# Two more doubled weight slots, mix's last block after the up product, and down slots last in the final pair

**Trace summary.** The page is one execution under the profiler, slowest core; times in us unless marked ns, Lnnn a source line. Parts: engine busy times, 40 slices in busy tenths (PEclk is TensorE's granted clock), DMA queues, the critical chain, the costliest instruction groups (busy, mean ns, idle before and its releaser), DMA issues.

```text
span 643.3 us, 7250 instructions
## 1 busy us (share of the span) xinstructions
PE 606.5 (94%) x2516; PEld 252.6 (39%) x2516; DVE 154.0 (24%) x349; ACT 109.9 (17%) x247; POOL 87.8 (14%) x80
## 2 busy tenths in 40 slices
PE   6997999999997999999999999989998998999997
PEld 3453554553342334333333433333332333333345
DVE  1063664541114021211202121111212121111222
ACT  2046445131110101011010101101010101010131
POOL 3024231011002101011010101101010101001400
PEclk9998999899997999999999999989998999899999
DMA  8899911949999999999999999999999999999001
GB/s 291 318 265 367 393 68 44 382 195 406 421 416 375 370 416 422 421 421 421 420 422 420 421 421 422 419 422 421 421 421 422 420 422 421 420 422 391 28 16 49
DMA packets 37724, 226.02 MB, mean 351 GB/s; under 512 B 5497, under 2 KB 8129, under 8 KB 13132
## 3 DMA queue, kind: packets, MB, share of 16 engines
q1 hardware_dynamic: 32560, 219.43, 84.0%
q10 hardware_dynamic: 2812, 4.34, 2.3%
q0 software_dynamic: 2336, 2.05, 1.2%
HBM read 229.67 MB, written 2.12 MB: 360 GB/s over the span
## 4 chain that ended last, share of the span: by engine, by line
PE 54%; DMA 34%; issue 6%; ACT 2%; DVE 2%; ACTq 1%; POOL 1%; SPq 0%; POOLq 0%; DVEq 0%
DMA ring<-in_w_exp_gate 28%; PE bank L728 23%; PE bank L741 9%; PE bank L768 5%; PE bank L839 4%; PE bank L565 4%; DMA wo_space<-in_w_out 4%; DMA pg_space<-bias_scratch 2%; PE bank L522 1%; PE bank L713 1%; DMA bias_scratch<-qn_space 1%; ACTq L859 1%; PE bank L754 1%; PE bank L546 1%; PE bank L479 1%
## 5 line engine op out<-in xcount | busy, mean ns | idle before, releaser
L728 PE MATMUL bank<-ring,wo_space 128*64 128x512 f32 x960 | 238.7, 610 | 8.6 <-DMA ring<-in_w_exp_gate 8.6
L728 PEld LDWEIGHTS bank<-ring,wo_space 128*64 128x64 f32 x960 | 72.9, 139 | 166.3 <-issue 166.1
L1365 DVE TENSOR_TENSOR xs<-xs,bank 128x512 f32<-128x512 f32 x64 | 43.9, 687 | 137.9 <-PE bank L768 137.9
L768 PE MATMUL bank<-wo_space 128*128 128x512 f32 x128 | 68.7, 643 | 0.0
L741 PE MATMUL bank<-pg_space,wo_space 128*64 128x512 f32 x256 | 56.7, 594 | 3.6 <-issue 3.6
L741 PE MATMUL bank<-ring,wo_space 128*64 128x512 f32 x256 | 56.7, 594 | 3.0 <-issue 2.7
L432 POOL TENSOR_TENSOR wo_space<-zero 128x1024 f32<-128x1024 f32 x15 | 28.8, 1921 | 199.2 <-PE bank L713 187.1
L1014 ACT ACTIVATE wo_space<-bank 128x512 f32<-128x512 f32 x16 | 9.6, 598 | 207.0 <-PE bank L728 207.0
L1369 DVE COPY wo_space<-bank 128x512 f32<-128x512 f32 x16 | 11.1, 692 | 140.1 <-PE bank L741 140.1
L479 PE MATMUL bank<-ring,xo_space 128*128 128x512 f32 x96 | 44.5, 616 | 0.0
L1006 ACT COPY wo_space<-bank 128x512 f32<-128x512 f32 x32 | 18.9, 589 | 139.0 <-PE bank L713 136.1
(11 more groups left out here) (172 smaller groups left out, 411.5 us busy)
## 6 DMA issues: line engine op xcount, KB each, us to landing
ring<-in_w_exp_gate SPq DMA_DIRECT2D x64, 1024.0 KB, 21.5
ring<-in_w_exp_up SPq DMA_DIRECT2D x56, 1024.0 KB, 20.1
ring<-in_w_exp_down SPq DMA_DIRECT2D x32, 1024.0 KB, 15.8
pg_space<-in_w_exp_down SPq DMA_DIRECT2D x32, 1024.0 KB, 17.9
qn_space<-in_w_exp_up SPq DMA_DIRECT2D x8, 1024.0 KB, 19.8
ring<-in_w_in SPq DMA_DIRECT2D x8, 768.0 KB, 14.4
ring<-in_w_ple_gate SPq DMA_DIRECT2D x4, 1024.0 KB, 18.3
pg_space<-bias_scratch ACTq DMA_DIRECT2D x1, 2048.0 KB, 12.6
```

Source lines behind the costliest of these rows:

```text
L728: mm = pe.matmul(bank[e * SLOTS:(e + 1) * SLOTS, 2 + part, :], xTe[:, 4 * half + k, e * SLOTS:(e + 1) * SLOTS], w[e][:, k, :], start=(half ...
L768: pe.matmul(bank[:, 4 * j + n, :], swT[:, j * P:(j + 1) * P], y_sb[:, n * 512:(n + 1) * 512], start=True, stop=True).then_inc(mix_mm, 1)
L1365: V.tensor_tensor(xn, xn, bank[:, 4 * j + n, :], ALU.add).then_inc(mix_added, 1)
```

**Starting point.**

| what | before |
|---|---|
| time, median of three | 647.25 us |
| the profiled execution: time, span | 645.07 us, 643.3 us |
| TensorE (PE) busy, share of the span | 606.5 us, 94% |
| bytes moved by DMA | 226.02 MB, mean 351 GB/s |
| chain that ended last: PE, DMA, issue | 54%, 34%, 6% |
| start of a pair's down products, two pairs in a row | 217.98 and 246.12 us (28.1 us apart) |
| PE's matmuls of L728 that waited for gate slots from DMA | 7 times, 8.6 us, longest 2.6 us |
| the last load of the stream (w_ple_gate), issued after pair 14 has read its slots | from 577.4 us |
| h read for the first gather; products of p's second half | until 134.68 us; 158.57 to 162.27 us |

**Reference program.**

```python
x = x + mix @ w_out[i]
hf = rms_norm(x, ffn_norm[i]).reshape(B * S, D)
x = x + hier_moe(hf, ...)        # per expert: (silu(xb @ w_g[e]) * (xb @ w_u[e])) @ w_d[e], weighted back onto x
gate = jax.nn.sigmoid(rms_norm(x, ple_norm[i]) @ w_ple_gate[i])
x = x + gate * rms_norm(p[i] @ w_ple_proj[i], ple_out_norm[i])
```

**Modification.** Slots 5 and 6 get a second place too: 5 in the space of p's projection weight (w_pp), 6 in that of h. Their first use there, for pair 1, waits for p's products and for the write of h_rows and the first gather. The products of p's second half go from behind pair 0 to between its up product and its transposes, and their banks from 5 and 4 to 6 and 7; the norm of PL is split, and its last part stands inside VectorE's step for pair 1. The last of the four mix blocks goes behind the up product, the transposes of act come ahead of those of the tokens and weights, and ScalarE and VectorE follow that order. For the last pair the load order is 5, 6, 7, 0 to 4, 8 to 11. GpSimd's fetch of rows for pair 2 goes behind its root for p's norm.

```diff
--- before.py
+++ after.py
@@ -68,7 +68,7 @@
     KP = PD // P
     PAIRS = E // 2
     RING = 12
-    TWICE = range(7, RING)
+    TWICE = range(5, RING)
     SLOT = 2048
     ROUNDS_MAX = T // SLOTS
     assert NT == 2 and KD == 8 and IN_W == 1536 and F == 512 and RING * SLOT == 2 * 3 * KD * F
@@ -109,6 +109,8 @@
         one_hot = qh_space[0:BUCKETS + 1, 0, 0:2 * TOEP].rearrange("p (g m) -> p g m", g=2)
         o_sq = [qh_space[:, j, :].rearrange("p (g i t) -> p g i t", g=2, i=4) for j in range(NT)]
         h = qh_space
+        ht_place = qn_space[:, :, :].rearrange("p a c -> p (a c)")
+        h_place = qh_space[:, :, :].rearrange("p a c -> p (a c)")
         kT_space = sb("kT_space", [P, 512])
         kT = kT_space[:, :].rearrange("p (g t) -> p g t", g=2)
         p_sb = kT_space[:, :].rearrange("p (j c) -> p j c", j=NT)
@@ -119,7 +121,8 @@
         gB = sb("gB", [P, D])
 
 
-        w_pp = wo_space[:, 0:2048].rearrange("p (k n) -> p k n", k=KP)
+        w_pp_place = wo_space[:, 0:2048]
+        w_pp = w_pp_place.rearrange("p (k n) -> p k n", k=KP)
         swT = wo_space[:, 2048:2304]
         silu = wo_space[:, 2304:2816]
         act = wo_space[:, 2816:3328]
@@ -233,8 +236,8 @@
         def place(s, odd):
             if s not in TWICE or not odd:
                 return ring[:, s, :]
-            if s == TWICE[0]:
-                return qn_space[:, :, :].rearrange("p a c -> p (a c)")
+            if s < 8:
+                return (w_pp_place, h_place, ht_place)[s - TWICE[0]]
             return pg_space[:, (s - 8) * SLOT:(s - 7) * SLOT]
 
         def slot_of(s, odd):
@@ -265,7 +268,7 @@
         PJ_BANKS = [((1, 2), (0, 6)), ((1, 0), (2, 6))]
 
         GATE = [(0, 0, 512, 6), (0, 512, 512, 7), (1, 0, 512, 1), (1, 512, 256, 5), (1, 768, 256, 2)]
-        PP_BANKS = [(5, 6), (5, 4)]
+        PP_BANKS = [(5, 6), (6, 7)]
         XF_BANKS = [(2, 0), (3, 4)]
         H_BANKS = (0, 6)
 
@@ -297,27 +300,35 @@
             sp.wait_ge(h_ready, 2)
             sp.dma_start(h_rows[0:P, :], h[:, 0, :]).then_inc(h_out, 16)
             sp.wait_ge(pv_mm, 4)
-            for s in TWICE[1:]:
+            for s in range(8, RING):
                 sp.dma_start(place(s, True), expert_slot(1, s)).then_inc(landed(s, True), 16)
             sp.wait_ge(logit_mm, 2)
-            sp.dma_start(place(TWICE[0], True), expert_slot(1, TWICE[0])).then_inc(landed(TWICE[0], True), 16)
+            sp.dma_start(ht_place, expert_slot(1, 7)).then_inc(landed(7, True), 16)
             sp.wait_ge(h_ready, 4)
             sp.dma_start(h_rows[P:2 * P, :], h[:, 1, :]).then_inc(h_out, 16)
             sp.dma_start(gB[:, :], t["ple_out_norm"].partition_broadcast(P).rearrange("q a c -> q (a c)")).then_inc(ple_in, 16)
 
-            def pair_loads(i, pair, odd):
-                for s in (*TWICE, *range(TWICE[0])):
+            sp.wait_ge(h_out, 32)
+            sp.wait_ge(gather_mm, 2)
+            sp.dma_start(h_place, expert_slot(1, 6)).then_inc(landed(6, True), 16)
+
+            def pair_loads(i, pair, odd, slots=(*TWICE, *range(TWICE[0]))):
+                for s in slots:
                     sp.wait_ge(slots_read, RING * (i - (2 if s in TWICE else 1)) + (s + 1))
-                    if s == TWICE[1]:
+                    if s == 8:
                         sp.sem_inc(pair_asked, 1)
                     sp.dma_start(place(s, odd), expert_slot(pair, s)).then_inc(landed(s, odd), 16)
 
             for s in range(TWICE[0]):
                 sp.wait_ge(slots_read, s + 1)
                 sp.dma_start(place(s, True), expert_slot(1, s)).then_inc(landed(s, True), 16)
-            with sp.Fori(0, PAIRS // 2 - 1) as turn:
+            sp.wait_ge(pp_mm, 5)
+            sp.dma_start(w_pp_place, expert_slot(1, 5)).then_inc(landed(5, True), 16)
+            with sp.Fori(0, PAIRS // 2 - 2) as turn:
                 pair_loads(turn * 2 + 2, turn * 2 + 2, False)
                 pair_loads(turn * 2 + 3, turn * 2 + 3, True)
+            pair_loads(PAIRS - 2, PAIRS - 2, False)
+            pair_loads(PAIRS - 1, PAIRS - 1, True, (5, 6, 7, *range(TWICE[0]), 8, 9, 10, 11))
             sp.wait_ge(n_ready, 1)
             more = sp.value_load(n_i[0:1, 3:4], min_val=0, max_val=ROUNDS_MAX - 1)
             with sp.If(more > 0):
@@ -438,9 +449,9 @@
 
             pool.wait_ge(h_out, 32)
             rows_by_slot(0)
-            rows_by_slot(1)
             pool.wait_ge(pp_var, 1)
             pool.tensor_tensor(st[:, 54:56], st[:, 44:46], neghalf[:, 0:2], ALU.pow).then_inc(pp_root, 1)
+            rows_by_slot(1)
             pool.wait_ge(n_ready, 1)
             before_last = pool.value_load(n_i[0:1, 2:3], min_val=PAIRS - 2, max_val=PAIRS * ROUNDS_MAX - 2)
             with pool.Fori(1, before_last) as previous:
@@ -786,19 +797,24 @@
                 if has_next:
                     pe.wait_ge(row_ready, i + 1)
                 gate_or_up(odd, turn, i, 1, 0)
-                if previous is not None:
+                gate_or_up(odd, turn, i, 1, 1)
+                if previous is None:
+                    for n in range(2):
+                        project_p(1, n)
+                else:
                     mix(previous, 1, 1)
-                    pe.wait_ge(mix_added, 4 * previous + 6)
-                gate_or_up(odd, turn, i, 1, 1)
+                    pe.wait_ge(mix_added, 4 * previous + 7)
+                act_transposes(i)
+                if has_next:
+                    slot_transposes(i + 1, 0)
                 if previous is not None:
                     pe.wait_ge(mix_added, 4 * previous + 8)
-                if has_next:
-                    slot_transposes(i + 1, 0)
                 weight_transposes(i)
-                act_transposes(i)
                 if has_next:
                     slot_transposes(i + 1, 1)
-                if previous is not None:
+                if previous is None:
+                    pe.wait_ge(mix_added, 4)
+                else:
                     pe.wait_ge(y0_ready, previous + 1)
                     pe.wait_ge(y1_ready, previous + 1)
                 down(odd, turn, i)
@@ -811,9 +827,6 @@
             gather_first(1)
             pe.wait_ge(pp_out, 3)
             pair_step(None, False, 0, True)
-            pe.wait_ge(swt_ready, 1)
-            for n in range(2):
-                project_p(1, n)
             turns = pe.value_load(n_i[0:1, 1:2], min_val=PAIRS // 2 - 1, max_val=PAIRS * ROUNDS_MAX // 2 - 1)
             before_last = pe.value_load(n_i[0:1, 2:3], min_val=PAIRS - 2, max_val=PAIRS * ROUNDS_MAX - 2)
             n_pairs = pe.value_load(n_i[0:1, 0:1], min_val=PAIRS, max_val=PAIRS * ROUNDS_MAX)
@@ -1012,14 +1025,18 @@
                 if previous is not None:
                     actv.wait_ge(act_ready, previous + 1)
                 ACTF(silu, bank[:, 2, :], ACT.Silu).then_inc(silu_ready, 1)
+                if previous is None:
+                    projected_p(1, 0, pp_out, 1)
+                actv.wait_ge(act_mm, i + 1)
+                actv.copy(actT.rearrange("p m s -> p (m s)"), bank[:, 4, :]).then_inc(actt_ready, 1)
+                if previous is None:
+                    projected_p(1, 1, mix_added, 4)
                 if has_next:
                     tokens_in(i + 1, 0)
-                actv.wait_ge(act_mm, i + 1)
-                actv.copy(actT.rearrange("p m s -> p (m s)"), bank[:, 4, :]).then_inc(actt_ready, 1)
+                actv.wait_ge(swt_mm, i + 1)
+                actv.copy(swT, bank[:, 5, 0:NT * P]).then_inc(swt_ready, 1)
                 if has_next:
                     tokens_in(i + 1, 1)
-                actv.wait_ge(swt_mm, i + 1)
-                actv.copy(swT, bank[:, 5, 0:NT * P]).then_inc(swt_ready, 1)
                 actv.wait_ge(y0_mm, i + 1)
                 actv.copy(y_sb[:, 0:512], bank[:, 6, :]).then_inc(y0_ready, 1)
 
@@ -1038,8 +1055,6 @@
             tokens_in(0, 0)
             tokens_in(0, 1)
             pair_step(None, True)
-            projected_p(1, 0, pp_out, 1)
-            projected_p(1, 1, mix_added, 4)
 
             actv.wait_ge(n_ready, 1)
             n_pairs = actv.value_load(n_i[0:1, 0:1], min_val=PAIRS, max_val=PAIRS * ROUNDS_MAX)
@@ -1391,27 +1406,36 @@
                 if previous is not None:
                     for n in range(2):
                         add_mix(previous, n + 1, 0, n)
-                    for n in range(2):
-                        add_mix(previous, n + 3, 1, n)
+                    add_mix(previous, 3, 1, 0)
+                    if isinstance(previous, int):
+                        normed_p()
                 dve.wait_ge(silu_ready, i + 1)
                 dve.wait_ge(slots_read, RING * i + 8)
                 V.tensor_tensor(act, silu, bank[:, 3, :], ALU.mult).then_inc(act_ready, 1)
+                if previous is not None:
+                    add_mix(previous, 4, 1, 1)
                 if has_next:
                     take_y1(i)
 
+            def p_variances():
+
+                dve.wait_ge(pp_out, 4)
```

(25 more changed lines are left out.)

**Predicted.** Transfers were taken to set the pace in the pair loop, 30 us a pair against 28.1 us of TensorE work. Terms of +1.6 - 0.2 - 1.0 us counted for nothing; leaning to faster, it predicted 646.0 us, range 641.0 to 650.0.

**After the run.** Run time went down by 0.55%.

The changed kernel takes 640.92 us (median of 20 runs, 638.51 to 648.24); the kernel before, over 20 runs beside it, 645.64 us. The ratio is 0.9945, 95% interval 0.9925 to 0.9965: faster by about half a per cent, 3.5 us. The ratio compares the fast executions only; the two medians, over all, lie 4.7 us apart. The profiled execution has a span of 641.1 us (before 643.3 us).

What follows compares the result with a forecast made beforehand.

Steps and rivals of the forecast that it cites:

- The stream sets the pace: Pair loop: transfers at 416 to 422 GB/s need about 30 us for a pair's twelve slots, against 28.1 us of TensorE work.
- the hole at 132 us: Idle transfer time at 132 us (4 GB/s): one new slot's gain and the queue's 2 us behind the other cancel.
- The new slots fill the hole from 204 us on: The transfer dip at 204 to 220 us and the next 8 us should fill, worth 2.5 to 4.3 us.
- this stall's removal: TensorE's wait and slow clock at 196 to 204 us disappear, but TensorE only reaches the transfers sooner.
- The order puts a pair's start two slots, 5 us, later: Seven doubled slots, not five, queue ahead of a pair's gate slots: 5 us later; net, middle pairs 0.7 to 2.5 us later.
- The last pair no longer waits: Final pair, down slots loaded last: no wait for transfers, worth 0.2 us (pair 14 finished 577.4 us, wait ended 577.6 us).
- The mix block fills the 0.70 us: Last two pairs: the last mix block fills the 0.70 us in which TensorE waited for act, about 1 us.
- The strongest other side: Whole kernel: stream kept ahead, the 5 us of order unpaid, about 639.5 us; faster by over 1% given 0.13.

**Why the prediction was right, and which terms were wrong.**

The forecast was 646.0 us (641.0 to 650.0) from 647.25 us, with most of the chance on a change within 1% and a lean to faster. Measured were 640.92 us against 645.64 us, 3.5 us faster (ratio 0.9945, 0.9925 to 0.9965). The verdict, a change within 1%, holds. The sum behind it does not: its terms came to 0.4 us slower, and the verdict holds because 1% leaves room for over 6 us either way.

The main cause of the gain is the final pair's load order together with the shorter TensorE work of a pair. Ratios to the kernel before: load order alone 0.9999 (0.9968 to 1.0030), new mix order with the move of p's products and norm alone 0.9998 (0.9954 to 1.0042), the two together without the new slots 0.9950 (0.9909 to 0.9991), everything but the load order 1.0018 (0.9976 to 1.0060), everything but the new mix order 0.9996 (0.9949 to 1.0044). That the load order is needed, and that it is not enough alone, is clear of the noise; that the new mix order is needed too rests on medians whose intervals just overlap. The traces give the mechanism. The time from the start of pair 14 to the start of pair 15 is the longer of two: the landing of pair 15's gate slots, 30.5 us after pair 14's start in each kernel with the old load order (30.47, 30.48 and 30.49 us), and TensorE's own work on pair 14. The new order takes the first away. The second is then 30.05 us with the old mix order (28.3 us and 1.7 us of slow clock, in both kernels that had this), 27.4 us with the new one where the clock stayed full, and 30.3 us where it cost 2.9 us. So in the profiles the load order pays little wherever pair 14 begins at half clock, with either mix order.

Two things stay open. Where the new mix order and the move of p's norm stood alone, the profiled execution was 3.3 us shorter than before from pair 0 to the end, and the median was not shorter at all. And the same stretch took as long in the profiles without the slots with the new load order (501.6 us) as without it (501.8 us), since the clock cost 2.9 us in the first; only the medians, taken side by side (642.67 and 646.33 us), tell these two apart.

Step by step:

- The stream sets the pace at 421 GB/s, 30 us a pair against 28.1 us of work: right for the second half. The first pairs live on what was loaded ahead and start 28.1 us apart before and 27.2 us after; the first that waits for gate slots is pair 9 before and pair 5 after. From there on pairs start 29.9 to 31.0 us apart wherever the old order holds, mostly 30.5 us, also where the work is 27.2 us. Shortening the work by 0.95 us per pair only brings TensorE to the waits sooner: they rise from 8.6 to 23.1 us in all.
- At the hole at 132 us, the slot in h's space and the queue standing behind the slot in w_pp's space cancel: right. The four kernels with the slots moved 137 to 256 GB/s from 136 to 140 us where the others moved 0 to 70, and 360 or 361 GB/s from 140 to 160 us where the others moved 388 to 406.
- The new slots fill the hole from 204 us on, worth 2.5 to 4.3 us: right in its size, wrong in its cause. The hole at 204 to 228 us (350 GB/s) closes without the slots (421 GB/s) once TensorE no longer waits 3.6 us for VectorE's selection of pair 2's rows, which stood behind 4.12 us of p's norm. I wrote that this stall's removal only brings TensorE to the transfers sooner, and missed that the stall also delayed the release of slots.
- The order puts a pair's start two slots, 5 us, later; net 0.7 to 2.5 us: mis-sized. Counted from pair 0's token row, pair 14 starts at 409.0 to 409.3 us with the slots and at 406.9 and 407.1 us with everything of the rest but the slots, 2.1 us later. Against the kernel before (409.1 us) the net is zero: what the move of p's norm gives, the slots take back. Another kernel with the loads of before up to pair 14 started it at 407.8 us, so a net of 1.3 us is not excluded. Whether the slots cost anything in the end is open. With the new load order, the time with them (0.9945) and without (0.9950) cannot be told apart.
- The last pair no longer waits, 0.2 us: the most mis-sized term. In the two profiles the step from pair 14 to pair 15 shrank from 30.47 to 27.40 us, 3.1 us: 0.9 us of shorter work, 0.4 us of wait, and 1.7 us of slow clock, which fell on pair 14's first products before and not after. I had read the 0.2 us from a pair that began at half clock (5.37 us for its first 16 products instead of 3.65 us) and put the clock at nothing; at full clock 28.3 us of work against 30.5 us of transfers leaves 2.1 us. That the clock stayed full in the profile after is luck of the execution: without the slots it cost 2.9 us.
- The mix block fills the 0.70 us in each of the last two pairs, about 1 us: mis-sized, 0.95 us in a middle pair (28.13 to 27.18 us) and 1.4 us in the last. The new order of the transposes also took the steps of 0.39 and 0.83 us in front of the down products, which I had in the trace and had not counted. In the last pair 0.70 us of VectorE stays in the chain, now the addition of a mix block.
- The strongest other side, a stream kept 5 us ahead, did not happen: pair 14 starts no earlier.

Measured in the two profiles from pair 0 on, the terms are 0 for the start of pair 14, 0.4 us for the wait, 1.7 us for the clock and 2.3 us for the shorter work, against a forecast of 1.6 us slower, 0.2 us, nothing and 1.0 us.

A further test gave pair 14 the same load order as pair 15. Nothing else was touched, and the ratio went to 0.9897 (0.9854 to 0.9939): the wait at pair 14 went too, and was not paid elsewhere. It had been forecast at 0.988 to 0.992 before it ran. The Trainium skill ("DMA: Bandwidth & Descriptors", section "Queues, rings and completion order") says that on each DMA engine descriptors are consumed in ring order. The traces agree: in the profile after, the slots asked for between 502 and 566 us land in the order in which they were asked for, mostly 2.5 us apart, and a gate slot asked for at 524.33 us lands 25.04 us later, behind those asked for before it.

**What to carry to other kernels.**

Where two limits are nearly equal (30.5 us of transfers ahead, 28.3 us of work that a slow clock can stretch to 30.05 us), removing one is worth at most the gap between them, and removing both can be worth more than the sum: work out the next limit before pricing a step at the wait that it removes. In a stream that is the bottleneck, ask for the first-needed tiles first near the end, since a prefetch queued ahead of them delays the start. And before a new buffer is credited with filling a hole in the transfers, look whether a stall of the engine that frees the buffers made the hole.

**What the runs showed of the hardware that was not expected.**

TensorE's clock fell at some waits of 2.1 to 3.6 us for a gate slot and not at others, so the length of a wait does not tell its cost: after a wait of 2.11 us the first 16 products took 5.35 us, after one of 3.12 us they took 3.65 us, and in all eight profiles 26 of 45 waits above 2.0 us were followed by slow first products and none of 28 below. Without the new slots, around pair 14's start:

```profile
541.00:545.00 4.00, 0.45 (x4) 0.13 (x4) 1.45 (x3) 0.00 (x0) 0.00 (x0) 0.88 1.01 422
545.00:549.00 4.00, 4.00 (x10) 1.25 (x12) 0.00 (x0) 0.00 (x0) 0.00 (x0) 0.50 1.02 424
549.00:553.00 4.00, 4.00 (x15) 1.64 (x12) 0.16 (x1) 0.00 (x0) 0.00 (x0) 0.77 0.97 397
```

The granted clock falls at the end of a wait of 3.55 us, is 0.50 (1.2 of 2.4 GHz) from 545 to 549 us, and is on its way back to full in the last stretch (0.77). The Trainium skill ("TensorE: Matmul & The Clock Gate", section "HAM oscillation — how this bites in real kernels") describes a kernel in which each block starts cold after a wait for DMA. These traces agree in kind, though only 26 of 45 such waits led to a slow start, at 1.4 to 2.9 us a time. While the stream limits, the loss is hidden, as pairs keep starting some 30.5 us apart; it counts in the last pair that waited, as there nothing behind it waits for transfers. It may also count early, where a slow TensorE frees slots late: in two kernels with the same loads up to pair 14, the granted clock was 0.57 and 0.79 at 196 to 204 us, the stream then moved 350 and 374 GB/s up to 228 us, and pair 14 started 409.1 and 407.8 us after pair 0's token row. That is one profile of each and does not prove it.
